# A layer on eight cores: eight weight slots multiplied unsplit, eight places for the modulation weights, sixteen late landing places

## The edit

The first eight slots (EARLY) are no longer split: TensorE multiplies them in float32 with xT, and waits for the tile of xT and not for its halves. The ring of ada_w has eight places (before: six). The tail has sixteen late landing places in tiles of H (before: ten), two of which share a semaphore. In head 0 the sums of the decay and what follows them stand four steps later in the list, and the last spreading of the gate row stands at piece 60 of the kv slots (before: 63).

```diff
@@ -45,7 +45,7 @@
 
 SLOT = 512
 RAW, RAW_MORE = 6, 12
-LATE_LANDINGS = 10
+LATE_LANDINGS = 16
 IN_VALUES = range(RAW_MORE, RAW_MORE + 4)
 IN_H = RAW_MORE + 4
 LANDINGS = IN_H + LATE_LANDINGS
@@ -99,10 +99,10 @@
 
 
 WIDE = 2 * SLOT
-ADA_RING = 6
+ADA_RING = 8
 ADA = [(c, k) for c in range(4) for k in range(KT)]
 ADA_COL = [D, 0, D + WIDE, WIDE]
-EARLY, EARLY_MORE = 6, 8
+EARLY, EARLY_MORE = 8, 10
 HEAD0_LATE, GATES_LATE = 6, 14
 
 
@@ -126,7 +126,7 @@
 VALUES_FROM = AT["kv", 0, 11]
 LAND_IN = {"heads": (*range(RAW), 8, 9, 11), "middle": range(RAW), "kv": (*IN_VALUES, *((VALUES_FROM + r) % RAW for r in range(RAW))),
            "tail": (*range(IN_H, LANDINGS), *range(RAW), 6, 7, 10, 11)}
-ADA_ROUNDS = [0] * RAW + [len(range(r, len(ADA), ADA_RING)) for r in range(ADA_RING)] + [0] * (LANDINGS - RAW_MORE)
+ADA_ROUNDS = [0] * RAW + [len(range(r, len(ADA), ADA_RING)) for r in range(ADA_RING)] + [0] * (LANDINGS - RAW - ADA_RING)
 LAND, LAND_VALUE, LAND_BEFORE = [], [], []
 for at in range(len(SLOTS)):
     ring, turn = LAND_IN["middle"], at
@@ -139,11 +139,11 @@
     place = ring[turn % len(ring)]
     LAND_BEFORE.append(max([n for n in range(at) if LAND[n] == place], default=-1))
     LAND.append(place)
-    LAND_VALUE.append(16 * (LAND.count(place) + ADA_ROUNDS[place]))
+    LAND_VALUE.append(32 * LAND.count(place) if place >= IN_H else 16 * (LAND.count(place) + ADA_ROUNDS[place]))
 
 
 WHOLE = (2, 5, 8, 11, 14)
-SPLIT = [slot[0] != "gate" and not (slot[0] == "out" and slot[2] in WHOLE) for slot in SLOTS]
+SPLIT = [n >= EARLY and slot[0] != "gate" and not (slot[0] == "out" and slot[2] in WHOLE) for n, slot in enumerate(SLOTS)]
 USED = [sum(slot[0] != "gate" for slot in SLOTS[:n + 1]) for n in range(len(SLOTS))]
 RANK = [sum(SPLIT[:n + 1]) for n in range(len(SLOTS))]
 GATED = [n + 1 - USED[n] for n in range(len(SLOTS))]
@@ -152,7 +152,7 @@
     if not SPLIT[at]:
         PART.append(None)
         PART_BEFORE.append(-1)
-        PLACES.append(8 if at > WINDOW_END else 4)
+        PLACES.append(8 if at > WINDOW_END else 6 if at < EARLY else 4)
         continue
     count = 8 if at > WINDOW_END else 6 if what == "unit" or (what == "own" and b < 12) else 4
     turn = sum(SPLIT[:at]) % count
@@ -324,7 +324,7 @@
             return where.enter_context(nc.sbuf_tensor(name, shape, dt))
 
         s = {n: ctx.enter_context(nc.semaphore(n)) for n in SEMAPHORES}
-        landed = [ctx.enter_context(nc.semaphore(f"landed{r}")) for r in range(LANDINGS)]
+        landed = [ctx.enter_context(nc.semaphore(f"landed{r}")) for r in range(IN_H + LATE_LANDINGS // 2)]
         ada_landed = landed[RAW:RAW + ADA_RING]
         x_tail, y_out = [s["x_tail0"], s["x_tail1"]], [s["y_out0"], s["y_out1"]]
 
@@ -440,7 +440,7 @@
 
 
         gsum = [mrow[:, :], cz[:, :, :].rearrange("p k n -> p (k n)"), con[:, 1:5, :].rearrange("p k n -> p (k n)")]
-        SPREAD_AT = [PLACE[AT["kv", i // KT, i % KT]] for i in (27, 37, 56, 63)]
+        SPREAD_AT = [PLACE[AT["kv", i // KT, i % KT]] for i in (27, 37, 56, 60)]
 
 
         K_AT, V_AT = [end_of("kv", 0), end_of("kv", 2)], [end_of("kv", 1), end_of("kv", 3)]
@@ -534,7 +534,7 @@
 
         def arrival(n):
 
-            return landed[LAND[n]], LAND_VALUE[n]
+            return landed[LAND[n] if LAND[n] < IN_H else IN_H + (LAND[n] - IN_H) // 2], LAND_VALUE[n]
 
         block = ctx.enter_context(nc.Block())
 
@@ -943,7 +943,7 @@
             g0 = PLACE[HEAD0] + GATES_LATE
             def tanh_set():
                 act.add_instruction(mybir.InstLoadActFuncSet(name=nc.get_next_instruction_name(), act_func_set_id=EXP_TANH_SET, engine=mybir.EngineType.Activation))
-            steps += [(g0 + 9, beta_rows), (g0 + 13, gate_exps), (g0 + 15, gate_ln), (g0 + 16, tanh_set), (g0 + 18, gate_sums), (g0 + 20, gate_last)]
+            steps += [(g0 + 9, beta_rows), (g0 + 13, gate_exps), (g0 + 15, gate_ln), (g0 + 16, tanh_set), (g0 + 22, gate_sums), (g0 + 24, gate_last)]
 
 
             def mod_row(c):
@@ -965,8 +965,6 @@
                 if m in H_PLACES:
                     h_high(H_PLACES[m])
             mod_row(3)
-            for n in range(EARLY):
-                split_hi(act, n)
             for k in range(KT // 2, KT):
                 h_high(k)
                 if k == 11:
@@ -1331,7 +1329,7 @@
             def gates_there():
                 dve.wait_ge(s["gates"], GATE_STEP["gates"])
             g0 = PLACE[HEAD0] + GATES_LATE
-            steps += [(g0 + 12, gate_in), (g0 + 14, gate_beta), (g0 + 15, gate_decay), (g0 + 19, gate_rest), (g0 + 22, gates_there)]
+            steps += [(g0 + 12, gate_in), (g0 + 14, gate_beta), (g0 + 15, gate_decay), (g0 + 23, gate_rest), (g0 + 26, gates_there)]
             steps.sort(key=lambda x: x[0])
 
 
@@ -1401,8 +1399,6 @@
             for k in (14, 15):
                 h_scale(k)
             mod_row(3)
-            for n in range(EARLY):
-                split_lo(dve, n, "lo_dve")
             mod_col(3)
 
             def h_low(k):
@@ -1570,11 +1566,9 @@
 
             def gates_there():
                 pool.wait_ge(s["gates"], GATE_STEP["gates"])
-            steps += [(PLACE[HEAD0] + GATES_LATE + 12, take_over), (PLACE[HEAD0] + GATES_LATE + 22, gates_there)]
+            steps += [(PLACE[HEAD0] + GATES_LATE + 12, take_over), (PLACE[HEAD0] + GATES_LATE + 26, gates_there)]
             for k in range(KT // 2):
                 h_low(k)
-            for n in range(EARLY):
-                split_lo(pool, n, "lo_pool")
             for k in range(KT // 2, KT, 2):
                 h_low(k)
                 if k == 10:
@@ -1861,7 +1855,7 @@
                 for i, c in enumerate((UPPER, BLOCK, ROWS_A, ROWS_B)):
                     ins = mm(ps[:, LEV, i * n:(i + 1) * n], con[:, c, :], g, start=True, stop=True)
                 ins.then_inc(s["gates"], 1)
-            steps += [(PLACE[HEAD0] + GATES_LATE + 8, beta_rows), (PLACE[HEAD0] + GATES_LATE + 10, beta_turn), (PLACE[HEAD0] + GATES_LATE + 17, cumulate)]
+            steps += [(PLACE[HEAD0] + GATES_LATE + 8, beta_rows), (PLACE[HEAD0] + GATES_LATE + 10, beta_turn), (PLACE[HEAD0] + GATES_LATE + 21, cumulate)]
             steps.sort(key=lambda x: x[0])
 
 
@@ -1915,13 +1909,17 @@
                         pe.wait_ge(s["conv_done"], ui - 1)
                     else:
                         pe.wait_ge(s["ada_row"], 8)
-                if ui < 2:
+                if ui < 2 and SPLIT[n]:
                     h_ready(pe, 4 * c + quarter)
                 cols = slice(N - Q_COLS, N)
                 blocks = range(4) if WIDTH[n] == 1 else [quarter]
                 for a in blocks:
                     k = 4 * c + a
                     w = slice(a * P, (a + 1) * P)
+                    if not SPLIT[n]:
+                        pe.wait_ge(s["h_full"], k + 1)
+                        ins = mm(ps[:, ui % 2, :], landing(n)[:, w], xT[:, k, :], start=k == 0, stop=False)
+                        continue
                     if UNITS[u] == "q":
                         mm(ps[:, ui % 2, 0:2 * Q_COLS].rearrange("p (a n) -> p a n", a=2), part(n, 0)[:, w], H[:, k, :, cols],
                            start=k == 0, stop=k == KT - 1, skip_group_check=True)
@@ -1941,6 +1939,10 @@
                     pe.wait_ge(s["u_sb"], HEADS)
                 if k == 0 and b == 13:
                     pe.wait_ge(s["gate_sb"], 2)
+                if not SPLIT[n]:
+                    pe.wait_ge(s["h_full"], k + 1)
+                    mm(ps[:, 2 + b % 2, :], xT[:, k, OWN], landing(n), start=k == 0, stop=False).then_inc(s["used"], 1)
+                    return
                 if b == 0:
                     h_ready(pe, k)
                 three(ps[:, 2 + b % 2 if b < 12 else NAT, :], Hh[:, k, OWN], Hl[:, k, OWN], n, k == 0, k == KT - 1).then_inc(s["used"], 1)
```

## The computation

```python
mod = silu(c) @ ada_w + ada_b                  # ada_w 2048 x 6144 float32
shift, scale, gate = split(mod, 3)
h = rms_norm(x, norm_w) * (1 + scale) + shift  # x 512 x 2048
z = h @ w_in     # q|k|v, gate path and beta/decay logits of A; q, k, v, gate of B; merge gates
o_a = gated_delta_rule(conv_silu(q, k, v), g, beta)     # 8 heads, blocks of 64 frames
o_b = band_attention(q_b, k_b, v_b)                     # 8 heads
merged = sigmoid(m_a) * (o_a @ w_proj_a) + sigmoid(m_b) * (o_b @ w_proj_b)
y = x + gate * (merged @ w_out)
```

## Baseline

| | |
|---|---|
| median of 3 runs | 1035.46 us |
| the profiled execution, its own time | 1037.78 us |
| its span, slowest core (1) | 1036.0 us |
| spans of the eight cores | 1011.2 to 1036.0 us |
| TensorE busy | 933.9 us, 90% |
| VectorE, ScalarE, GpSimd busy | 559.9, 437.8, 568.3 us |
| HBM read | 197.20 MB, 193 GB/s |
| on the chain that ended last | TensorE 64%, DMA 12% (9% ada_w pieces), VectorE 11%, GpSimd 6% |

### Its profile

The page is one execution under the profiler, slowest core; times in us unless marked ns, Lnnn a source line. Parts: engine busy times, 40 slices in busy tenths (PEclk is TensorE's granted clock), DMA queues, the critical chain, the costliest instruction groups (busy, mean ns, idle before and its releaser), DMA issues.

```text
span 1036.0 us, 17098 instructions; the slowest of 8 cores (1011.2 to 1036.0 us)
## 1 busy us (share of the span) xinstructions
PE 933.9 (90%) x6436; PEld 677.5 (65%) x6436; DVE 559.9 (54%) x965; ACT 437.8 (42%) x955; POOL 568.3 (55%) x515
## 2 busy tenths in 40 slices
PE   2787788789999999999999999999979999989997
PEld 0232135667777787777778777677747887768664
DVE  1012254466655747566574756733774537636954
ACT  1231023535544454454535446543424334336743
POOL 2001146476857667675766768854784347734532
PEclk9888888889999999999999999999999999999999
DMA  9897983465544556465555655756669576677996
GB/s 243 290 326 228 303 276 92 121 175 157 169 142 139 150 170 188 144 176 152 151 145 167 189 150 164 209 168 186 195 189 257 173 220 210 149 220 216 274 279 210
DMA packets 145285, 200.98 MB, mean 194 GB/s; under 512 B 11293, under 2 KB 79126, under 8 KB 144564
## 3 DMA queue, kind: packets, MB, share of 16 engines
q1 hardware_dynamic: 136704, 184.59, 60.8%
q10 hardware_dynamic: 8052, 14.66, 4.8%
q0 software_dynamic: 448, 0.65, 0.5%
HBM read 197.20 MB, written 2.66 MB: 193 GB/s over the span
## 4 chain that ended last, share of the span: by engine, by line
PE 64%; DMA 12%; DVE 11%; POOL 6%; issue 4%; ACT 3%; SPq 0%; ACTq 0%; DVEq 0%; POOLq 0%
PE ps L1907 29%; PE ps L1931 15%; DMA wide_raw<-in_ada_w 9%; PE ps L1654 3%; PE ps L1900 3%; PE ps L1596 3%; POOL wlo L615 2%; PE ps L1725 1%; PE ps L1712 1%; DMA qB<-in_w_out 1%; PE ps L1992 1%; PE ps L1926 1%; DVE wlo L615 1%; DVE xT L1387 1%; ACT whi L608 1%
## 5 line engine op out<-in xcount | busy, mean ns | idle before, releaser
L1907 PE MATMUL ps<-whi,H 128*128 128x512 f32 x876 | 320.3, 415 | 17.1 <-POOL wlo L615 10.9
L615 POOL TENSOR_TENSOR wlo<-raw,whi 128x512 fp32r<-128x512 f32 x147 | 208.9, 1431 | 140.5 <-ACT whi L608 140.2
L1907 PEld LDWEIGHTS ps<-whi,H 128*128 128x128 f32 x876 | 165.3, 189 | 64.4 <-POOL wlo L615 18.2
L608 ACT ACTIVATE whi<-raw 128x512 fp32r<-128x512 f32 x234 | 143.5, 632 | 112.0 <-PE ps L1907 67.2
L1907 PE MATMUL ps<-wlo,H 128*128 128x512 f32 x438 | 172.0, 393 | 0.0
L1931 PE MATMUL ps<-H,whi 128*128 128x512 f32 x352 | 120.2, 423 | 1.3 <-POOL wlo L615 1.3
L1900 PE MATMUL ps<-wide_raw,cz 128*32 128x512 f32 x256 | 77.2, 792 | 37.3 <-DMA wide_raw<-in_ada_w 35.9
L615 DVE TENSOR_TENSOR wlo<-raw,whi 128x512 fp32r<-128x512 f32 x87 | 75.2, 866 | 56.7 <-ACT whi L608 56.3
L1907 PEld LDWEIGHTS ps<-wlo,H 128*128 128x128 f32 x438 | 83.1, 190 | 16.1 <-issue 4.1
L615 POOL TENSOR_TENSOR Ol<-raw,Oh 128x512 fp32r<-128x512 f32 x49 | 72.9, 1495 | 20.0 <-ACT Oh L608 19.9
L1561 POOL TENSOR_TENSOR H<-xT,H 128x512 fp32r<-128x512 f32 x12 | 17.7, 1483 | 116.9 <-ACT H L912 116.9
(11 more groups left out here) (334 smaller groups left out, 1828.8 us busy)
## 6 DMA issues: line engine op xcount, KB each, us to landing
raw<-in_w_in SPq DMA_DIRECT2D x286, 256.0 KB, 4.3
wide_raw<-in_ada_w SPq DMA_DIRECT2D x64, 512.0 KB, 9.8
gB<-in_w_in SPq DMA_DIRECT2D x34, 256.0 KB, 3.1
qB<-in_w_in SPq DMA_DIRECT2D x32, 256.0 KB, 3.1
vB<-in_w_in SPq DMA_DIRECT2D x32, 256.0 KB, 5.0
late_raw<-in_w_out SPq DMA_DIRECT2D x32, 256.0 KB, 10.2
gB<-in_ada_w SPq DMA_DIRECT2D x30, 256.0 KB, 3.1
raw<-in_ada_w SPq DMA_DIRECT2D x22, 256.0 KB, 4.8
```

The costliest lines, as they stand in the source:

```text
L608: act.activation(for_split(part(n, 0), n), for_split(landing(n), n), ACT.Copy).then_inc(s["hi"], 1)
L615: eng.tensor_tensor(for_split(part(n, 1), n), for_split(landing(n), n), for_split(part(n, 0), n).bitcast(F32), ALU.subtract).then_inc(s[se ...
L1907: ins = mm(out, x, part(n, low), start=first and m == 0, stop=final and m == 2)
```

## On the chip

Run time went down by 1.4%.

The changed kernel took 1022.15 us (median of 4 runs), the kernel before 1035.69 us (median of 4 runs on the same chip): a ratio of 0.9861, interval 0.9822 to 0.9901. That is 13.5 us less, where 7.5 us less were forecast. Spans of the eight cores: 997.1 to 1019.9 us (before: 1011.2 to 1036.0).

What follows compares the result with a forecast made beforehand. It took ada_w loads to bind until about 144 us, VectorE's chain to 166 us, and loads the tail. Terms 2.5 + 1.5 + 2 + 3 = 9 us, cut to 7.5 for other waits, gave 1028 us, range 1022 to 1034.5.

Steps and rivals of the forecast that it cites:

- the fourth: Tail: six more late landing places let 1.5 MB (5.4 us of loads) go out in emptier slices before; taken as 3 us.
- two more places for ada_w: ada_w loads, to about 144 us: two more places shrink the hole around 96 to 102 us; taken as 2.5 us.
- eight slots unsplit: 144 to 166 us, chain over VectorE: h begins about 2 us sooner, TensorE's products cost 2.7 us more; net 1.5 us.
- gate steps four pieces later: TensorE's 4.90 us wait for the decay at 188 us: 2.8 us of other products go before it; taken as 2 us.
- That net: 144 to 166 us: 2.7 us of dearer products, most in time TensorE used to wait, leave 1.5 us gained from unsplit slots.
- The price of a float32 product: TensorE, first eight slots: 0.86 us against 0.70 us for three fp32r products; 17 products cost 2.7 us more at full clock.
- h begin about 2 us sooner: VectorE, 144 to 166 us: without the early splits the second half of h, begun at 149.20, starts about 2 us sooner.
- the hole can shrink by that much at most: ada_w loads, 96 to 102 us: two more places are 1 MB, 3.6 us at 293 GB/s, the most the hole can shrink.
- loads bind the end of the tail: Tail: loads run at a share of 0.99 and the chain ends in 12.92 us of a w_out load, so loads bind.
- The strongest way to the other side: Unsplit slots delay next loads up to 10 us, TensorE waits after 165 us: 1038 us; 0.06 for slower by over 0.2%.

## Looking back

### Why the prediction had the direction and missed the size

The kernel became faster, as forecast, but the gain is 13.5 us and not 7.5, and the time lies on the lower edge of the range (1022 to 1034.5 us; 1022.15 us in the median of four, 1021.65 in the median of the three behind the ratio). Three terms were too small, the reason of the fourth was wrong, and a fifth was missing. That the fourth and fifth together measured 2.2 us, near the 3 us that the fourth had alone, is luck. In the mean of the cores, where stages can be compared, with the sizes worked out from the kernels with and without each part:

```
us                                              predicted   measured
two more places for ada_w                       -2.5        -5.2
eight slots unsplit                             -1.5        -6.4
gate steps four pieces later                    -2.0        -4.1
six more late landing places                    -3.0        -2.1 alone
last gate product three pieces sooner           not seen    -4.9 alone
the last two together                                       -2.2
```

**The main cause of the measured outcome** is the start of head 0. From the end of the ada_w stage to head 0's first k the kernel took 57.1 us before and 47.6 after, 9.5 of the 19.4 us that the cores gained in the mean: TensorE was idle for 7.3 us less of it, and busy at the lower clock for 9.0 us less. With the early slots split again that way takes 54.0 us, with the gate steps put back 51.7 us. The shorter ada_w stage (6.9 us in these two executions, 5.2 over eight kernels) comes next, and the tail last (2.2 us).

**Unsplit slots and gate steps: the waits were counted, the clock was not.** The prediction named the wait of 3.79 us for a low half and the 4.90 us for the decay, and priced the change by waits alone, less 2.7 us of dearer products: 1.5 us net for the splits and 2 us for the gates, 3.5 us together, against 9.5 us. That net is the step that failed. On this way TensorE was idle for 10.7 us in the mean before and 3.4 after, 8.2 with the early slots split again: 7.3 us less, where the prediction's two terms, before the dearer products, hold 6.2. The rest is the clock. TensorE was busy at 1.2 GHz for 14.5 us of this way before, 5.5 after, 13.5 with the slots split again, and 8.6 with the gate steps put back (six cores). With the gate steps put back, the same product started every 0.43 us behind a wait of 4.84 us and every 0.23 us some 8 us later. By these starts 9.0 us fewer at the lower level are worth 9.0 x (1 - 0.23 / 0.43) = 4.2 us, an estimate; less the 2.7 us of dearer products that is 1.5 us of busy time, and the trace has 2.3 us (46.5 to 44.2). The Trainium skill (TensorE: Matmul & The Clock Gate, Terms) puts the penalty at about the time at the lower level times one less the clock ratio. By that rule the 9.0 us are an estimate of 4.5 us, and the trace agrees.

The price of a float32 product was right: in the changed kernel eight slot pieces behind each other start 3.44 / 4 = 0.86 us apart, where 0.86 had been taken. What the early splits cost VectorE was too small in the prediction. It had h begin about 2 us sooner without them; h began 1.7 us sooner after the modulation row, and its first three steps took 2.08 us where they had taken 4.97 beside GpSimd's splits. With the early slots split again they took 4.99. That GpSimd's work beside them is what slowed them is the likely reading and was not tried by itself.

**The ring: "the hole can shrink by that much at most" (3.6 us) was wrong.** The step counted one hole and gave two places the time of 1 MB once. There were several holes, each of which the two places shorten: the mean share was 0.84 between 24 and 48 us and 0.92 between 96 and 120 us before, 0.93 and 1.00 after. With the ring back at six places alone the stage ended at 142.0 us instead of 133.8; over four kernels of each kind the difference is 5.2 us.

**The late landing places: right that loads bind the end of the tail, wrong that more places let them go out sooner.** The prediction asked how many places there are and not when each comes free. Six of the loads got places that are free only after TensorE's last use of a tile of H, later than the split places that they had; 1.5 MB less were moved between 880 and 920 us, and the queue issues in order. With ten places and all else of the change, the kernel took 1015.54 us, 6.1 us less. How much of this is the places' is less certain than its sign, since the mean tail differs by 2 to 3 us, and the slowest core of the changed kernel's profile has by far its longest tail (330.5 us for 323.2 in the mean). In the kernel before, sixteen places alone cost nothing: the tail became 2.1 us shorter in the mean, the time 1.0 us, which is no clear difference. So the sign of this term hangs on the next.

**The gate product three pieces sooner was left out of the sum.** The waits of the kernel before show TensorE 5.2 us idle for the last gate sum near 927 us, and the change moves just that. Alone in the kernel before it gave 1031.26 us for 1034.7. Beside sixteen late places it brought nothing to the tail (323.2 us with it, 323.3 without), though the wait was gone; where its time went is not shown core by core.

**The strongest way to the other side** (later loads for the next slots after 165 us) did not come: in the slowest core TensorE ran from 140.27 to 173.5 us without a wait, and its waits for splits between 189 and 198 us are 3.7 us. Places that come free later did cost, but in the tail.

The terms of the mean give -5.2 - 6.4 - 4.1 - 2.2 = -17.9 us against -19.4 measured. The slowest core gained 13.5 to 16 us, less than the mean: before, core 2 ended 25 us ahead of core 1, and no term here says which core is last. That the late places cost more once the gate wait is gone is shown by the runs; that this wait gives the loads their time is read from the windows and was not tried by itself.

### What to carry to other kernels

Price a wait of TensorE by its length and by the stretch of slow matmuls behind it (here 4.2 of 9.5 us), and look in the granted clock for both before pricing what removes it. Before adding landing places to a queue that issues in order, ask for each new place when it comes free, against the place that the load had: six places that came free later held up the loads behind them. A ring's depth pays in every hole of the stage, not once, and small moves in a diff are to be held against the list of waits one by one. Two parts that act on the same stretch are to be tried together and apart: either of the two in the tail brought something alone, and the pair no more than one of them.

### What was not expected of the hardware

- Four 128 x 512 float32 products, each recorded as two instructions, started within 5.08 us right after the turns of the last modulation row (granted clock 0.68) and within 3.44 us once it was at 1.00: 1.27 and 0.86 us each, in the same kernel.
- Between 48 and 72 us the ada_w stage moved 316 to 322 GB/s with six pieces under way and 323 to 328 GB/s with eight (four kernels of each, mean of eight cores loading at once), at shares of 0.98 to 0.99 in both: most of what the two places bring is fewer holes, not faster loads. The Trainium skill (HBM Reference, Specifications (TRN2)) gives a core about 358 GB/s when both cores of a pair load; the trace stays below that, at 327 GB/s with a share of 1.00 between 96 and 120 us.
- VectorE's three steps of h, 128 x 512 each, took 4.97 us (kernel before) and 4.99 us (early slots split again) beside GpSimd's work on other tiles, and 2.08 us in the changed kernel, where GpSimd began its next step 1.5 us into them.
- The two parts of one change weren't additive: sixteen late places gave a ratio of 0.9980 in the kernel before and cost beside the sooner gate product (0.9861 with them, 0.9799 without).
